# Moving a chain of four subtractions and additions per weight block from GpSimd to VectorE

## What was changed

POOL keeps the two loads, the wait for the sums and the store of each item. The four operations go to VectorE (DVE), into its one stream of instructions, as `weight_sum(i)` at the end of chosen units: the first unit at which 432 matmuls have been passed in the order of the units, and from there every 96 matmuls one (four units of 24). Those fall into blocks 0, 1, 2 and the first unit of block 4. VectorE waits there for the item's two loads.

```diff
+def sum_room(c):
+    first = 24 * N + 4 * KH * P
+    return c["top"][:, first:first + 2 * KH * P].rearrange("p (e n) -> p e n", e=4)
+
 def weight_sums(nc, t, c, s, f):
-    first = 24 * N + 4 * KH * P
-    v = c["top"][:, first:first + 2 * KH * P].rearrange("p (e n) -> p e n", e=4)
-    a11, a12, a21, a22 = (v[:, e, :] for e in range(4))
+    v = sum_room(c)
     moved, made = f["sums_moved"], c["piece_lo"]
...
                 nc.gpsimd.dma_start(v[:, 2 * x:2 * x + 2, :], src).then_inc(moved, 16)
-            pool.wait_ge(moved, sums_stored(n) - 16)
-            nc.gpsimd.tensor_tensor(a22, a21, a22, ALU.add).then_inc(made, 1)
-            pool.wait_ge(made, SUM_MADE + 4 * n + 1)
-            nc.gpsimd.tensor_tensor(a21, a21, a11, ALU.subtract).then_inc(made, 1)
-            pool.wait_ge(made, SUM_MADE + 4 * n + 2)
-            nc.gpsimd.tensor_tensor(a11, a22, a11, ALU.subtract).then_inc(made, 1)
-            pool.wait_ge(made, SUM_MADE + 4 * n + 3)
-            nc.gpsimd.tensor_tensor(a12, a12, a11, ALU.subtract).then_inc(made, 1)
             pool.wait_ge(made, SUM_MADE + 4 * n + 4)
             rows = s["w_s"][4 * (n // 2) * P:4 * (n // 2 + 1) * P, cols]
             nc.gpsimd.dma_start(rows.rearrange("(e p) n -> p e n", e=4), v).then_inc(moved, 16)
...
+        sum_units, products = [], 0
+        for v, u in enumerate(units):
+            products += 3 * {"D": HF, "P": KD + KP}.get(u["kind"], KD)
+            if len(sum_units) < SUMS and products >= 3 * KD * 18 + 12 * KD * len(sum_units):
+                sum_units.append(v)
+        sum_at = {v: i for i, v in enumerate(sum_units)}
...
+            def weight_sum(i):
+                a11, a12, a21, a22 = (sum_room(c)[:, e, :] for e in range(4))
+                dve.wait_ge(sums_moved, sums_stored(i) - 16)
+                nc.vector.tensor_tensor(a22, a21, a22, ALU.add).then_inc(c["piece_lo"], 1)
+                dve.wait_ge(c["piece_lo"], SUM_MADE + 4 * i + 1)
+                nc.vector.tensor_tensor(a21, a21, a11, ALU.subtract).then_inc(c["piece_lo"], 1)
+                dve.wait_ge(c["piece_lo"], SUM_MADE + 4 * i + 2)
+                nc.vector.tensor_tensor(a11, a22, a11, ALU.subtract).then_inc(c["piece_lo"], 1)
+                dve.wait_ge(c["piece_lo"], SUM_MADE + 4 * i + 3)
+                nc.vector.tensor_tensor(a12, a12, a11, ALU.subtract).then_inc(c["piece_lo"], 1)
...
                 for n, r in taps_of[v]:
                     taps(n, r)
+                if v in sum_at:
+                    weight_sum(sum_at[v])
```

More of the change, by code:

```diff
@@ L2588, in finish @@
         }
+        sums_moved = sem("sums_moved")
+        sum_units, products = [], 0
[4 more added lines that the diff above has]
+        sum_at = {v: i for i, v in enumerate(sum_units)}
         taps_of = {v: [(n, r) for n in tap_plan for r, (w, _) in enumerate(tap_plan[n]) if w == v] for v in range(NU)}
@@ L2624, in finish @@
             "e_out": e_out, "y_out": y_out, "stored": stored, "p_in": p_in, "p_hi": p_hi, "p_lo": p_lo,
-            "sums_moved": sem("sums_moved"), "u_raw": sem("u_raw"),
+            "sums_moved": sums_moved, "u_raw": sem("u_raw"),
         }
```

## The computation

```python
h = h + jnp.concatenate([att, cv], axis=-1) @ w_out      # 1024 x 1024
u = rms_norm(h, g_ffn)
gate, up = jnp.split(u @ w_gate_up, 2, axis=-1)          # 1024 x 2 * 2816
h = h + (jax.nn.silu(gate) * up) @ w_down                # 2816 x 1024
g = jax.nn.sigmoid(rms_norm(h, g_ple) @ w_ple_gate)      # 1024 x 1024
return h + g * (p @ w_ple_proj)                          # 256 x 1024
```

## Baseline

| | |
|---|---|
| time, median of 3 runs | 2625.72 us |
| time of the profiled execution | 2627.26 us |
| its span | 2625.5 us |
| PE busy (matmul) | 2603.7 us, 99% |
| DVE busy | 1808.7 us, 69% |
| ACT busy | 1224.8 us, 47% |
| POOL busy | 467.4 us, 18% |
| granted TensorE clock | 0.999 |

### Its profile

One profiled execution on the slowest core, in us unless ns is written; L12 is line 12 of the kernel. 1 busy time (PEld: TensorE's weight loads), 2 busy tenths in 40 slices (PEclk: granted clock), 3 DMA queues, 4 the chain that ended last, 5 costly groups with the idle time before them and its releaser, 6 DMA issues.

```text
span 2625.5 us, 40468 instructions
## 1 busy us (share of the span) xinstructions
PE 2603.7 (99%) x14408; PEld 2543.1 (97%) x14408; DVE 1808.7 (69%) x3307; ACT 1224.8 (47%) x2244; POOL 467.4 (18%) x513
## 2 busy tenths in 40 slices
PE   9999999999999999999999999999999999999999
PEld 8999999999999999999999999999999999999999
DVE  4555568988978888777766877788438655665452
ACT  5444367777764323443334443333436443443453
POOL 6222200000001333222332333332200000000000
PEclk9999999999999999999999999999999999999999
DMA  5667798888667898898898898888885555555677
GB/s 202 213 215 237 245 358 260 273 275 262 220 222 244 293 304 284 290 344 287 309 322 303 292 323 308 310 320 315 294 326 173 168 164 158 172 163 168 193 241 237
DMA packets 316115, 675.05 MB, mean 257 GB/s; under 512 B 36588, under 2 KB 172652, under 8 KB 315372
## 3 DMA queue, kind: packets, MB, share of 16 engines
q1 hardware_dynamic: 297676, 609.55, 70.0%
q0 software_dynamic: 18240, 62.93, 6.7%
HBM read 514.28 MB, written 160.10 MB: 257 GB/s over the span
## 4 chain that ended last, share of the span: by engine, by line
PE 83%; DVE 8%; DMA 4%; ACT 2%; issue 2%; SPq 0%; POOL 0%; DVEq 0%; ACTq 0%; POOLq 0%
PE psum L198 51%; PE psum L2313 22%; PE psum L1509 3%; PE psum L1485 2%; DVE y L2906 2%; PE psum L1473 1%; PE psum L1472 1%; DMA x<-in_w_gu 1%; DVE wres L2859 1%; ACT wres L2736 1%; DMA a_cr<-in_cache 1%; DMA x<-in_w_down 1%; DVE ul L685 0%; POOL wres L628 0%; DVE wres L2100 0%
## 5 line engine op out<-in xcount | busy, mean ns | idle before, releaser
L198 PE MATMUL psum<-uh,wres 128*128 128x416 f32 x3936 | 1118.7, 356 | 6.4 <-DVE wres L2859 2.7
L198 PEld LDWEIGHTS psum<-uh,wres 128*128 128x128 f32 x3936 | 737.2, 188 | 19.6 <-DVE wres L2859 4.9
L198 PE MATMUL psum<-ul,wres 128*128 128x416 f32 x1968 | 688.1, 350 | 0.0
L2736 ACT ACTIVATE wres<-x 128x1024 fp32r<-128x1024 f32 (+2 forms) x234 | 268.6, 1148 | 646.9 <-PE psum L198 561.2
L198 PE MATMUL psum<-wres 128*128 128x416 f32 x2304 | 447.8, 352 | 2.8 <-DVE wres L2859 2.8
L198 PEld LDWEIGHTS psum<-wres 128*128 128x128 f32 x2304 | 430.3, 188 | 10.2 <-DVE wres L2859 3.8
L2313 PE MATMUL psum<-wres 128*128 128x416 f32 x2056 | 418.6, 352 | 3.1 <-issue 0.9
L2313 PEld LDWEIGHTS psum<-wres 128*128 128x128 f32 x2056 | 383.3, 188 | 12.2 <-issue 6.6
L198 PEld LDWEIGHTS psum<-ul,wres 128*128 128x128 f32 x1968 | 370.4, 188 | 6.6 <-issue 1.4
L2906 DVE SCALAR_TENSOR_TENSOR y<-c_top,vec,y 128x416 f32<-128x416 f32 (+1 forms) x600 | 338.2, 630 | 0.8
L1651 ACT ACTIVATE wres<-c_top 128x512 fp32r<-128x512 f32 (+1 forms) x306 | 184.0, 603 | 191.7 <-PE psum L2313 54.0
(11 more groups left out here) (280 smaller groups left out, 3455.7 us busy)
## 6 DMA issues: line engine op xcount, KB each, us to landing
x<-in_w_gu SPq DMA_DIRECT2D x132, 512.0 KB, 5.1
wres<-w_gu_lo SPq DMA_DIRECT2D x88, 512.0 KB, 6.1
x<-in_w_down SPq DMA_DIRECT2D x48, 704.0 KB, 6.0
w_gu_sums<-c_top POOLq DMA_DIRECT2D x60, 512.0 KB, 6.4
c_top<-w_gu_sums SPq DMA_DIRECT2D x120, 256.0 KB, 3.0
w_gu_lo<-wres SPq DMA_DIRECT2D x44, 512.0 KB, 6.2
c_top<-in_w_gu POOLq DMA_DIRECT2D x88, 256.0 KB, 6.0
wres<-w_down_lo SPq DMA_DIRECT2D x32, 704.0 KB, 7.5
```

What stands on the lines that cost most here:

```text
L198: mm = nc.tensor.matmul(out, w[wp](kw), u[up](ku), start=first and n == 0 and j == 0, stop=last and n == len(kts) - 1 and j == 2)
L2736: nc.scalar.activation(whi[v % 2][:, 0:kts, :], raw[v % 2][:, 0:kts, :], ACT.Copy).then_inc(hi_done, 1)
```

## Measured

Run time stayed within half a per cent, up by 0.27%.

The change made the kernel slower by 0.27%: 2632.74 us against 2624.36 us (medians of eight runs each; ratio on record 1.0027, 95% interval 1.0017 to 1.0037; the two medians by themselves lie 0.32% apart). The profiled execution took 2632.93 us, with a span of 2631.2 us against 2625.5.

A forecast was written before the change was run, and what follows sets the result against it. The prediction took TensorE, nearly full, to bound the kernel. It summed 3 us lost in block 0 (0.2 us per item), less 2 of 5.3 us given back, to about +1 us: 2626.5 us, range 2621 to 2636.

The forecast's parts named there:

- the room on the slow side: Block 0: late loads hold back low parts of weights TensorE needs one unit later, 1 us for each of 17 items; 2641 us.
- the two terms of the sum: Block 0: 3 us lost at 0.2 us per item, less 2 of the 5.3 us given back; about +1 us.
- That TensorE bounds the kernel and has something to lose only in block 0: TensorE is busy 200.00 of 200 us from 1200 us on; its only gap, 3.3 us, lies from 800 to 900.
- That a better VectorE can give back 5 us at most, of which 2 would come: VectorE costs TensorE 5.3 us in six waits for block 0's low parts of weights; 2 of it comes back.
- That VectorE's operations cost 1.6 us an item, half of it given back: Four added operations, 0.36 to 0.42 us each, 96 us in all; half returns as POOL no longer lengthens VectorE's operations.
- That block 0 would lose 0.2 us per item, 3 us in all: Block 0, about 17 items: VectorE, busy 83 to 86 of 100 us, has tight room; 0.2 us lost per item, 3 us.
- That loads which come late would hurt through waiting: At the longest, loads are 5 us late and VectorE stands still; in block 0 this could cost 1 us per item, 2641 us.

## Afterwards

### Why the prediction had the side right and the size wrong

The main cause: 1.7 us more of VectorE work at each of 17 places in block 0. In a version that waits for the loads at all 60 places, but does the four operations only at those 17, the kernel took 1.0032 of the time before; with the operations only at the 43 later places it took 0.9993, and with none at all 0.9985. So block 0's operations cost 0.47%, about 12 us (give or take 4 by the two intervals), and the later ones 0.08%, about 2 us, which may be nothing. Against that stands a gain of 0.16%, about 4 us, from taking the operations off GpSimd: a version with nothing of the sums on either engine but their transfers took 0.9984 (0.9972 to 0.9995). The whole change: 1.0027 (1.0017 to 1.0037), about 7 us. The parts add up to 10 us, which their errors allow.

The prediction was 2626.5 us, about 1 us more than before, within 2621 to 2636 us, with a chance of 0.65 for less than 0.2% either way and 0.23 for slower by more, which is what came. The time lies in the range, but in part by luck: the room on the slow side was left for late loads, which were not the main cause, and the two terms of the sum were both too small, with opposite signs.

Point by point:

- **That TensorE bounds the kernel and has something to lose only in block 0** was right. After the change it makes 2129 matmuls from 750 to 1170 us instead of 2166, 7.0 us lost, and is busy for 730.00 of the next 730 us, in which VectorE's waits for loads cost it nothing, as the prediction said.
- **That a better VectorE can give back 5 us at most, of which 2 would come**: the 2 was too small. Without the operations on either engine the kernel gains 0.16%, about 4 us. The bound of 5 was read from one line of TensorE's waits for VectorE; the same view has 1.5 and 0.8 us more in two others.
- **That VectorE's operations cost 1.6 us an item, half of it given back**: an item takes 1.7 us. Over the whole kernel VectorE has 102 us more to do and is 29.2 us busier, so about seven tenths come back. The reason is seen in the single operations: a tap took up to 1.222 us before and at most 0.653 after, and the last of GpSimd's four operations took from 0.735 to 2.004 us. The Trainium skill, "SBUF — State Buffer", section "SBUF: two separate sides", has VectorE and GpSimd share a port pair that one instruction holds exclusively, for VectorE operations with two inputs in SBUF against GpSimd ones that read it. The durations of this trace agree.
- **That block 0 would lose 0.2 us per item, 3 us in all**: this is the term that was mis-sized. It was 0.47%, about 12 us, or 0.7 us per item. The 3 us were meant with half of the work already given back, and the 12 us are not; with the gain counted on both sides, 8 us stand against 1. The step that failed is the one from "VectorE is busy for 83 to 86 of 100 us in block 0, so there is room" to a loss of 0.2 us of an item's 0.8: it took VectorE's idle share for its room and gave no working for the 0.2. In block 0 VectorE was busy for 340.93 of 420 us before; what the change added, with the giving back taken off, is about 10 us (an estimate: 344.84 us for 2129 matmuls, carried to 2166), and 7.0 us of TensorE's time went with it. The first 5.3 us (2194 matmuls without the sums on either engine, 2166 with them on GpSimd) had gone with about 20 us of busy time, on the same estimate by matmul. These are single profiled executions and so rough. Why the second addition is so much dearer is not shown. Two reasons fit: the less idle time VectorE has left, the dearer more work becomes; and on VectorE the sum is 1.7 us in one piece ahead of the next unit's work, while what GpSimd had cost it was spread over operations, many of them taps, for which nobody waits soon. No run here put the sums at other places or cut them up.
- **That loads which come late would hurt through waiting**, the way in which the time was to get as far as 2641 us: late loads came as forecast, with VectorE standing for 35.7 us in 15 waits, but only 9.6 us in four of them fell into block 0. They are not the main cause. With the waits and without the operations VectorE stood for 18.0 us in ten waits, 10.9 us of it in block 0, and the kernel took 2619.1 us, as against 2619.0 with no waits. On top of the work they add 0.09%, which the intervals do not separate from nothing. Only one long wait was seen to hurt: in a version that hands over from GpSimd to VectorE at the end of block 0, VectorE stood for 8.66 us at the start of a block and TensorE 6.8 us for it, and that version took 1.0041.

Why is a late low part dear in block 0? There the engines form a ring: VectorE's low part of a unit's weights frees the raw tile, SyncE then loads the weights of two units on, ScalarE rounds them to the high part, VectorE makes the next low part. The worst stall of the kernel after shows one turn of it (start, length, engine, operation, idle before):

```profile
1035.14 1.22 DVE L2862 TENSOR_TENSOR wres<-x,wres 128x1024 fp32r<-128x1024 f32 x1
...
1036.39 0.33 SPq L2641 DMA_DIRECT2D x<-in_w_down  x1
...
1044.09 1.38 ACT L2739 ACTIVATE wres<-x 128x1408 fp32r<-128x1408 f32 x1 [5.28 <-DMA x<-in_w_down]
1045.38 0.53 ACT L2767 ACTIVATE wres<-c_top 128x416 fp32r<-128x416 f32 x1
...
1045.94 0.59 DVE L2944 TENSOR_TENSOR wres<-c_top,wres 128x416 fp32r<-128x416 f32 x1 [3.12 <-ACT wres L2767]
1046.45 1.62 DVE L2862 TENSOR_TENSOR wres<-x,wres 128x1408 fp32r<-128x1408 f32 x1
...
1048.12 7.60 PE L198 MATMUL psum<-wres 128*128 128x416 f32 x31 [2.22 <-DVE wres L2862]
```

Three engines stand still in turn here: ScalarE for 5.28 us for weights, VectorE for 3.12 us for ScalarE (its low part of the hidden tile comes first in its order), TensorE for 2.22 us for VectorE. SyncE issued the load at 1036.39 us, 0.02 us after VectorE's low part was done, and the load took 7.68 us. From that low part's end to the end of the one two units on it is 11.7 us, where TensorE is done with two units of 24 matmuls in 9.1 us (48 at 0.19). And the item before lies in this chain. These are pieces of the chain of work that ended last, as the profile follows it back (start, length, what; L2956 to L2962 are an item's four operations):

```profile
1016.82 7.33 DMA x<-in_w_gu
...
1027.93 0.35 DVE c_top L2956
...
1029.21 0.42 DVE c_top L2962
1029.64 0.51 DVE c_top L3020
...
1030.75 1.22 DVE wres L2862
...
1035.14 1.23 DVE wres L2862
...
1036.39 7.68 DMA x<-in_w_down
```

So lateness of VectorE goes into the arrival of the weights, and from there back into VectorE. The stretch from 750 to 1170 us as a whole fits: these units' matmuls on TensorE have 63.8% of that chain in the kernel before, 33.0% in the kernel after and 38.0% with the operations in block 0 only, but 75.6% with them in the later blocks only and 79.2% with none; most of the rest are VectorE's operations and the loads. Such shares are not costs: the items' own loads and stores have 9.3% of it in the kernel after, and waiting for them cost nothing where the work was left out. No run opened the ring (with a third raw tile, say), so how much of the 12 us is the ring's is not shown. The prediction had seen that TensorE needs the low parts one unit later, but not that VectorE itself releases the loads.

### What to carry to other kernels

Before moving work onto an engine that is "only" 81% busy, look for a ring: does something that this engine does release a load whose arrival the engine waits for later? There the idle share does not tell the room: 1.7 us in one piece cost 0.7 us of the end each time, where in the later blocks, without such a ring and with VectorE 75% busy, 43 of the same pieces cost 0.08% together. Which of the two differences counts was not taken apart. When one change takes work from one engine and puts it on another, measure the taking away alone (here a gain of 0.16%) and the putting on alone (a loss of 0.34%, and 0.43% with the waits that come with it); the net of 0.27% hides both.

### What the runs showed of the hardware

A stop of TensorE can be followed by a stretch at half the clock. Right after the stop of 2.22 us in the kernel after, which ended at 1048.12 us, the granted clock was 0.50, its level of 1.2 GHz, and only 8 matmuls went by in 3 us, where 16 are usual. The kernel after in stretches about that place (stretch, its length, busy us and (count) of PE, PEld, DVE, ACT and POOL; clock; DMA share; GB/s):

```profile
1040.00:1045.00 5.00, 5.00 (x29) 4.95 (x28) 2.82 (x6) 0.91 (x1) 0.00 (x0) 1.00 1.00 381
1045.00:1048.00 3.00, 0.90 (x5) 0.54 (x3) 2.06 (x3) 2.30 (x4) 0.00 (x0) 0.99 0.40 166
1048.00:1051.00 3.00, 2.88 (x8) 2.76 (x9) 2.79 (x8) 0.42 (x1) 0.41 (x1) 0.50 0.59 124
1051.00:1055.00 4.00, 4.00 (x22) 3.95 (x22) 4.00 (x6) 0.55 (x1) 0.36 (x1) 0.95 1.06 392
```

Eight matmuls fewer at 0.19 us are 1.5 us on top of this one stop. The kernel before had a stop of 2.12 us that ended at 896.6 us, and behind it the clock stayed at 2.4 GHz:

```profile
894.00:897.00 3.00, 0.88 (x5) 0.52 (x4) 3.00 (x4) 1.38 (x1) 1.76 (x3) 1.00 0.31 121
897.00:900.00 3.00, 3.00 (x18) 2.98 (x17) 2.90 (x5) 0.55 (x1) 0.30 (x1) 1.00 1.02 249
```

So it does not come each time. That some runs have it and some have not may be part of the spread of single runs (2627.48 to 2638.67 us for the kernel after), which was not tried. The clocks on record point that way in one version, the one that hands over from GpSimd to VectorE at the end of block 0: its three slowest runs, 2637.21 to 2641.16 us, have a mean granted clock of 0.997, the other five, 2627.89 to 2632.06 us, 0.998 or 0.999.
